# A two-block decoder kernel: gain times x formed ahead of each norm's scale, a merge by bank, rotary additions by head group, first weights in halves

## The edit

- The product of `x` and the norm's gain is formed before the reciprocal root is there, in four pieces `XG` that lie in `sq` and `h` (by ScalarE, for norm 0 by VectorE). Behind the root VectorE multiplies the pieces by `rn`, the first one in two single tiles, ScalarE only rounds (and adds the shift), and VectorE subtracts. The second ScalarE pass that formed shifted pairs is gone.
- The last chunk of the merge is taken two blocks of columns at a time, and its first bank is released at half.
- The rotary query's four additions are four stages of their own, at four places of the list.
- The first weight chunk comes in two DMAs, is split in two halves, and TensorE waits for the second half midway.
- In the projection before norm 3 the VectorE split that stood behind `odo1` is moved behind the last sum of squares.

```diff
-                c(name, split=name != "odo2")
-                if name == "odo2":
+                held = name in ("odo1", "odo2")
+                c(name, split=not held)
+                if held:
                     st_("high", name)
                 if pair > behind:
                     st_("sumsq", (i, behind))
                     behind += 1
                 if BY[name]["last"]:
                     st_("square", (i, pair)), st_("square_add", (i, pair))
+                    if i < 8 and pair < 3:
+                        st_("xg", (i, pair))
                     pair += 1
                 if after is not None:
                     after()
             st_("sumsq", (i, 3))
+            if i == 3:
+                st_("low", "odo1")
...
-            c(f"uqr{l}"), c(f"uqn{l}"), st_("qrot", l), c(f"u{l}1"), c(f"uk{l}"), st_("pool", l), c(f"uv{l}")
+            c(f"uqr{l}"), c(f"uqn{l}"), st_("qrot", l), c(f"u{l}1"), st_("qadd", (l, 0)), c(f"uk{l}")
+            st_("qadd", (l, 1)), st_("pool", l), c(f"uv{l}")
...
+                if n < 2:
+                    st_("qadd", (l, n + 2))
...
+        XG = (sq[0], sq[1], h[:, 4:6, :], h[:, 2:4, :])
...
+                if n == 0:
+                    sp.dma_start(raw[0][:, 0:w // 2], stream[0:w * P].rearrange("(p w) -> p w", p=P)[:, 0:w // 2])\
+                        .then_inc(S["first_in"], 16)
+                    sp.dma_start(raw[0][:, w // 2:w], stream[0:w * P].rearrange("(p w) -> p w", p=P)[:, w // 2:w])\
+                        .then_inc(raw_in[0], 16)
+                    continue
...
+                        if n == 0 and at == len(turns) // 2:
+                            pe.wait_ge(S["low_ready"], 1)
...
+                    elif name.startswith("pa"):
+                        steps = [(k - rows[0], k, b) for two in (blocks[0:2], blocks[2:4]) for k in turns for b in two]
...
+                        if name.startswith("pa") and end and b == 1:
+                            mm.then_inc(S["merge_half"], 1)
...
+                if qt == 0 and hh < 4:
+                    pe.wait_ge(S["q_rope"], 4 * l + hh + 1)
...
+                act.wait_ge(S["first_in"], 16)
+                act.activation(high[0][:, 0:CHUNK // 2], raw[0][:, 0:CHUNK // 2], ACT.Copy).then_inc(S["first_half"], 1)
+
+            def times_gain(i, k):
+                g, _ = gain_and_shift(i)
+                return act.activation(XG[k // 2][:, k % 2, :], x[:, k, :], ACT.Copy, scale=g[:, k:k + 1])
+
+            def xg(a):
+                i, p = a
+                if i == 0:
+                    return
+                if p == 2:
+                    act.wait_ge(S["squares_added"], i + 1)
+                times_gain(i, 2 * p)
+                times_gain(i, 2 * p + 1).then_inc(S["xg_ready"], 1)
...
                     act.wait_ge(S["x_half"], i)
                     act.activation(h[:, 6, :], x[:, 6, :], ACT.Square).then_inc(S["square_half"], 1)
+                    if i < 8:
+                        times_gain(i, 6)
                     act.wait_ge(S["x_updated"], 4 * i)
                     act.activation(h[:, 7, :], x[:, 7, :], ACT.Square).then_inc(S["squares_ready"], 1)
+                    if i < 8:
+                        times_gain(i, 7).then_inc(S["xg_ready"], 1)
                     return
...
-                    g, shift = gain_and_shift(i)
-
-                    def scaled(dst, k):
+                    _, shift = gain_and_shift(i)
+
+                    def rounded(k, n):
+                        t = XG[k // 2][:, k % 2:k % 2 + n, :]
                         if shift is None:
-                            return act.activation(dst, h[:, k, :], ACT.Copy, scale=g[:, k:k + 1])
-                        return act.activation(dst, h[:, k, :], ACT.Identity, scale=g[:, k:k + 1], bias=shift[:, k:k + 1])
-
-                    for p in range(4):
+                            return act.activation(OH[:, k:k + n, :], t, ACT.Copy)
+                        return act.activation(OH[:, k, :], t[:, 0, :], ACT.Identity, bias=shift[:, k:k + 1])
+
+                    act.wait_ge(S["first_normed"], i + 1)
+                    rounded(0, 1).then_inc(S["first_high"], 1)
+                    act.wait_ge(S["normed"], 4 * i + 1)
+                    rounded(1, 1).then_inc(S["operand_high"], 1)
+                    for p in range(1, 4):
                         act.wait_ge(S["normed"], 4 * i + p + 1)
-                        ins = scaled(OH[:, 2 * p, :], 2 * p)
-                        if p == 0:
-                            ins.then_inc(S["first_high"], 1)
-                        scaled(OH[:, 2 * p + 1, :], 2 * p + 1).then_inc(S["operand_high"], 1)
-                        if shift is not None and p % 2:
-                            if p == 3:
-                                act.wait_ge(S["operand_low"], FILLS[f"n{i}"] + 2)
-                            scaled(sq[1][:, 0, :], 2 * p)
-                            scaled(sq[1][:, 1, :], 2 * p + 1).then_inc(S["act_shifted"], 1)
+                        if shift is None:
+                            ins = rounded(2 * p, 2)
+                        else:
+                            rounded(2 * p, 1)
+                            ins = rounded(2 * p + 1, 1)
+                        ins.then_inc(S["operand_high"], 1)
+                        if i == 0 and p == 1:
+                            high_upto(0)
...
+                    if p == 0:
+                        dve.wait_ge(S["gains_in"], 16)
+                    if p == 2:
+                        dve.wait_ge(S["squares_added"], 1)
+                    g, _ = gain_and_shift(0)
+                    for k in (2 * p, 2 * p + 1):
+                        ins = dve.tensor_scalar(XG[p][:, k % 2, :], x[:, k, :], g[:, k:k + 1], None, ALU.mult)
+                    ins.then_inc(S["xg_ready"], 1)
...
+                if name.startswith("pa") and name.endswith("1"):
+                    dve.wait_ge(S["merge_half"], int(name[2]) + 1)
...
+                        if i and i2:
+                            merged_low(l, p - 1)
+                            dve.wait_ge(S["products_done"], n + 1)
                         link(dve.scalar_tensor_tensor(out=zp, in0=zp, scalar=1.0, in1=ps[bank_of(ch, i)][:],
                                                       op0=ALU.add, op1=ALU.mult))
-                        if i:
+                        if i and not i2:
...
-                def times_rstd(p):
-                    dve.tensor_tensor(h[:, 2 * p:2 * p + 2, :], x[:, 2 * p:2 * p + 2, :],
-                                      rn[:].rearrange("p (a b) -> p a b", a=1).to_broadcast([P, 2, TOK]), ALU.mult)\
-                        .then_inc(S["normed"], 1)
-
-                def shifted(p):
-                    dve.wait_ge(S["normed"], 4 * i + p + 1)
-                    for k in (2 * p, 2 * p + 1):
-                        ins = dve.tensor_scalar(sq[0][:, k % 2, :], h[:, k, :], g[:, k:k + 1], shift[:, k:k + 1], ALU.mult,
-                                                ALU.add)
-                    ins.then_inc(S["dve_chain"], 1)
-                    chain[0] += 1
-                    marks[p] = chain[0]
+                _, shift = gain_and_shift(i)
+
+                def times_rstd(p, k=0, n=2):
+                    return dve.tensor_tensor(XG[p][:, k:k + n, :], XG[p][:, k:k + n, :],
+                                             rn[:].rearrange("p (a b) -> p a b", a=1).to_broadcast([P, n, TOK]), ALU.mult)
+
+                def pair(p):
+                    dve.wait_ge(S["xg_ready"], 4 * i + p + 1)
+                    if p == 0:
+                        times_rstd(0, 0, 1).then_inc(S["first_normed"], 1)
+                        times_rstd(0, 1, 1).then_inc(S["normed"], 1)
+                    else:
+                        times_rstd(p).then_inc(S["normed"], 1)
 
                 def low_of(p):
                     dve.wait_ge(S["operand_high"], FILLS[f"n{i}"] + p + 1)
                     if shift is None:
+                        ins = dve.tensor_tensor(OL[:, 2 * p:2 * p + 2, :], XG[p][:, 0:2, :], OH[:, 2 * p:2 * p + 2, :],
+                                                ALU.subtract)
+                    else:
                         for k in (2 * p, 2 * p + 1):
-                            ins = dve.scalar_tensor_tensor(out=OL[:, k, :], in0=h[:, k, :], scalar=g[:, k:k + 1],
-                                                           in1=OH[:, k, :], op0=ALU.mult, op1=ALU.subtract)
-                    else:
-                        if p % 2:
-                            dve.wait_ge(S["act_shifted"], 2 * (i - 4) + p // 2 + 1)
-                        else:
-                            dve.wait_ge(S["dve_chain"], marks[p])
-                        ins = dve.tensor_tensor(OL[:, 2 * p:2 * p + 2, :], sq[p % 2][:], OH[:, 2 * p:2 * p + 2, :],
-                                                ALU.subtract)
+                            ins = dve.scalar_tensor_tensor(out=OL[:, k, :], in0=XG[p][:, k % 2, :], scalar=shift[:, k:k + 1],
```

(78 more changed lines are left out.)

5 lines of the change are left out of this document (2 added, 3 removed).

## The program it belongs to

```python
def rmsnorm(x, g):
    return x * rsqrt(mean(x * x, -1) + EPS) * g

for i in range(2):                      # first block, norms 0 to 3
    h = rmsnorm(x, norm_mix[i])
    x = x + (even_mixer(h) if i == 0 else odd_mixer(h))   # attention of several kinds
    x = x + conv_ffn(rmsnorm(x, norm_ffn[i]))
for l in range(2):                      # second block, norms 4 to 7
    h = rmsnorm(x, ln1_g[l]) * (1.0 + sc1) + sh1
    u_pool, c_q, c_kv, k_rope, gz_a, gz_b = split(h @ w_in[l])
    y_a = pool_mixer(u_pool) @ p_pool[l]
    y_b = mla(c_q, c_kv, k_rope) @ p_attn[l]   # q and k have a rotary part: x*cos + rot(x)*sin
    merged = sigmoid(gz_a) * y_a + sigmoid(gz_b) * y_b
    x = x + g1 * (merged @ w_out[l])
    h2 = rmsnorm(x, ln2_g[l]) * (1.0 + sc2) + sh2
    x = x + g2 * (square(relu(h2 @ w_ff1[l])) @ w_ff2[l])
return rmsnorm(x, final_g)              # norm 8
```

## Baseline

| | |
|---|---|
| time, median of 3 runs | 1390.67 us (1380.75 to 1391.52) |
| time of the profiled execution | 1387.88 us, its span 1386.1 us |
| TensorE matmul busy | 1332.0 us, 96% |
| VectorE busy | 988.4 us, 71% |
| ScalarE busy | 724.8 us, 52% |
| GpSimd busy | 322.7 us, 23% |
| chain that ended last | TensorE 82%, VectorE 10%, ScalarE 4%, issue 3%, DMA 1% |
| granted TensorE clock, whole run | 0.994 of full |
| granted clock in 490 to 499 us / 717 to 732 us | 0.81 / 0.93 |

### Its profile

One profiled execution on the slowest core, in us unless ns is written; L12 is line 12 of the kernel. 1 busy time (PEld: TensorE's weight loads), 2 busy tenths in 40 slices (PEclk: granted clock), 3 DMA queues, 4 the chain that ended last, 5 costly groups with the idle time before them and its releaser, 6 DMA issues.

```text
span 1386.1 us, 25586 instructions
## 1 busy us (share of the span) xinstructions
PE 1332.0 (96%) x10934; PEld 1292.1 (93%) x10934; DVE 988.4 (71%) x1217; ACT 724.8 (52%) x915; POOL 322.7 (23%) x165
## 2 busy tenths in 40 slices
PE   6999999999999989999999999999999999999997
PEld 6889999999999989999889988999989898899997
DVE  5874799975566589998666766999766777743443
ACT  5646655544565366554554545544345464555431
POOL 5000054510000015540024001773001500177200
PEclk9999999999999999999999999999999999999999
DMA  8333666675555447777344445889834443555550
GB/s 289 122 129 109 272 244 243 256 267 207 180 185 183 143 165 265 278 277 245 122 172 160 153 163 213 293 306 349 346 122 167 161 159 123 178 189 200 193 183 31
DMA packets 40721, 278.72 MB, mean 201 GB/s; under 512 B 4640, under 2 KB 5152, under 8 KB 8992
## 3 DMA queue, kind: packets, MB, share of 16 engines
q1 hardware_dynamic: 33552, 226.23, 45.6%
q10 hardware_dynamic: 7056, 50.86, 10.1%
HBM read 276.02 MB, written 1.05 MB: 200 GB/s over the span
## 4 chain that ended last, share of the span: by engine, by line
PE 82%; DVE 10%; ACT 4%; issue 3%; DMA 1%; SPq 0%; DVEq 0%; ACTq 0%
PE bank L813 22%; PE bank L814 22%; PE bank L815 22%; DVE low L1490 3%; PE bank L781 2%; PE bank L774 1%; ACT high L1118 1%; PE bank L775 1%; PE bank L793 1%; PE bank L795 1%; PE bank L794 1%; PE bank L854 1%; DMA raw<-stream 1%; DVE h L1638 1%; PE bank L1084 1%
## 5 line engine op out<-in xcount | busy, mean ns | idle before, releaser
L1490 DVE TENSOR_TENSOR low<-raw,high 128x2048 fp32r<-128x2048 f32 (+3 forms) x223 | 500.7, 2249 | 209.6 <-ACT high L1118 208.9
L813 PE MATMUL bank<-op_high,low 128*128 128x256 f32 (+2 forms) x1928 | 547.3, 284 | 6.8 <-DVE low L1490 6.8
L815 PE MATMUL bank<-op_high,high 128*128 128x256 f32 (+2 forms) x1928 | 539.8, 280 | 0.0
L814 PE MATMUL bank<-op_low,high 128*128 128x256 f32 (+2 forms) x1928 | 539.7, 280 | 0.0
L1118 ACT ACTIVATE high<-raw 128x2048 fp32r<-128x2048 f32 (+3 forms) x223 | 407.6, 1829 | 162.4 <-PE bank L815 148.2
L813 PEld LDWEIGHTS bank<-op_high,low 128*128 128x128 f32 (+2 forms) x1928 | 363.4, 188 | 12.2 <-DVE low L1490 7.9
L815 PEld LDWEIGHTS bank<-op_high,high 128*128 128x128 f32 (+2 forms) x1928 | 365.5, 190 | 0.2
L814 PEld LDWEIGHTS bank<-op_low,high 128*128 128x128 f32 (+2 forms) x1928 | 362.3, 188 | 2.8 <-issue 2.2
L813 PE MATMUL bank<-act_high,low 128*128 128x256 f32 x864 | 241.8, 280 | 0.4 <-DVE low L1490 0.4
L814 PE MATMUL bank<-act_low,high 128*128 128x256 f32 x864 | 241.2, 279 | 0.0
L815 PE MATMUL bank<-act_high,high 128*128 128x256 f32 x864 | 240.8, 279 | 0.0
(11 more groups left out here) (292 smaller groups left out, 1776.0 us busy)
## 6 DMA issues: line engine op xcount, KB each, us to landing
raw<-stream SPq DMA_DIRECT2D x198, 1024.0 KB, 5.0
adaw<-ada ACTq DMA_DIRECT2D x28, 1024.0 KB, 6.7
adax<-ada ACTq DMA_DIRECT2D x20, 1024.0 KB, 5.3
raw<-stream SPq DMA_DIRECT2D x10, 768.0 KB, 5.8
raw<-stream SPq DMA_DIRECT2D x8, 512.0 KB, 3.5
raw<-stream SPq DMA_DIRECT2D x2, 640.0 KB, 3.9
x<-xT SPq DMA_DIRECT2D x2, 512.0 KB, 4.2
out<-h SPq DMA_DIRECT2D x1, 1024.0 KB, 3.9
```

The costliest lines, as they stand in the source:

```text
L813: pe.matmul(o, wl[:, w], oh[:, k, :], start=one, stop=False, skip_group_check=True)
L814: pe.matmul(o, wh[:, w], ol[:, k, :], start=False, stop=False, skip_group_check=True)
L815: mm = pe.matmul(o, wh[:, w], oh[:, k, :], start=False, stop=end, skip_group_check=True)
L1490: dve.tensor_tensor(low[m % SPLIT][:, 0:w], raw[m % RAW][:, 0:w], high[m % SPLIT][:, 0:w], ALU.subtract).then_inc(S["low_ready"], 1)
```

## On the chip

Run time went down by 1.2%.

| | before | after |
|---|---|---|
| time, median (lowest to highest) | 1387.68 us (1380.75 to 1391.52, 4 runs) | 1372.01 us (1364.96 to 1372.56, 4 runs) |
| ratio, with 95% interval | | 0.9876 (0.9841 to 0.991) |
| profiled execution: time, span | 1387.88, 1386.1 us | 1372.37, 1370.6 us |
| granted clock, whole run | 0.994 | 0.995 |

The change made the kernel faster by 1.2%, with an interval of 0.9 to 1.6%. The median lies within the predicted range, 5 us under the predicted 1377 us.

The account below looks back on a forecast made before the run. TensorE, busy 96% of the span, was taken as the bound, so only its waits could be saved: 6 + 4.5 + 3 + 2 us made 15.5, of which about 14 was kept, giving 1377 us, range 1366 to 1388.

Parts of the forecast that it names:

- Rotary part and odd projection: In both layers' rotary parts and the projection: spreading the additions removes most weight low-part waits and the clock dip, 6 us.
- most of the 7.2 us of waits for a weight's low part goes: Rotary part and odd projection: these waits, in four places, the longest 2.8 us, should mostly go with additions spread out.
- The dip of the clock: Rotary part and odd projection: the clock's dip to 0.93 behind the weight wait should go, within the 6 us.
- Norms: At the norms: little of 4.8 us before the first product goes; ending 4.0 us of low-operand waits gives 3 us.
- ScalarE's extra product ahead of the root: Norms: 0.42 us between the last two squares, costing about what the shorter first multiplication returns.
- the low operand: Norms: 4.0 us of TensorE waits for it end with the doubled ScalarE pass, giving 3 us.
- Start: First weights: with half a chunk to round and subtract, the ten first matmuls start 2 us earlier.
- Merge: Merge: of 5.6 us of waits for the rounded operand, release by bank saves 4.5 us.
- the merge's work hides under half a chunk: Merge: released by bank, its work is covered by half a chunk, saving 4.5 us.
- The allowance: Whole kernel: some of the 15.5 us sum comes back as waits elsewhere, so about 14 us is kept.
- The strongest other way: Whole kernel: gain products delay eight norms, moved additions hit attention, only start and merge pay; 1388 us; within 1%: 0.46.

## Afterwards

### Why the prediction was right, and where a step missed

The main cause of the gain is that TensorE, which is busy for 96% of the span and sets the end, stands still or runs at the lower clock for less time: 15.4 of the 15.7 us between the two traces are waits and what the clock loses behind them. This is counted from the gaps between the starts of the same matmuls in two traces, and so are the losses below unless a time is named. The largest single part are the rotary additions. With these alone put back together in one place, the two rotary stretches lost 6.4 us: in each layer TensorE's wait there was 2.86 us in place of 1.27 us (1.6 us), and behind it 16 matmuls came 213 ns apart in place of 113 (1.6 us), at a granted clock of 0.61 in 718 to 722 us in place of 1.00. The norms follow with 6.0 us, the halved first weights with 2.1 us, uncertain by about 1 us, the moved split at norm 3 with 0.8 to 1.5 us; the merge takes 1.2 us away. Together 14.1 to 14.8 us; the measured medians fell from 1387.68 to 1372.01 us.

- **Rotary part and odd projection, 6 us forecast: right, slightly small, and partly by luck.** They measured 6.4 us and 0.8 to 1.5 us. The reading was that VectorE has no spare time there and that the additions stand ahead of a split that TensorE needs; spread over four places they are still as long, up to 1.84 us, but the split is no longer behind them. The step that most of the 7.2 us of waits for a weight's low part goes did not hold as a sum. Only two of the four waits, 2.8 us each, lay in the rotary parts; the other two, 1.1 and 0.4 us, lay in the second FFN. And behind the two long ones stood waits of 1.3 us for ScalarE's `mv`, so that 3.2 us went and not 5.6. The dip of the clock, which the forecast named without a size, brought the other 3.2 us. The Trainium skill, page "SBUF — State Buffer", section "Who interferes with whom", says that a VectorE instruction with two SBUF inputs contends with a GpSimd instruction that reads SBUF. The trace agrees: the same addition took 1.84 us beside GpSimd's sums and 0.68 us behind them. Not every instruction beside the sums was slower: the split of a weight chunk at 1059.67 us kept its 2.29 us, where one beside them in the kernel before took 3.02 us.
- **Norms, 3 us forecast: the direction was right, the size half of what it was.** With the norms alone put back, 6.0 us were lost, 5.6 of them at the four norms with a shift. One step was that ScalarE's extra product ahead of the root costs about what the shorter first multiplication returns. That held on balance, though not at each norm: the first product came 0.4 us sooner at all four, 1.4 us in all, and at norms 5 and 7, where the last two tiles of `x` arrive together, the squares and sums ahead of it took 0.8 us longer, 1.6 us in all. At norms 4 and 6 the last tile arrives late enough for the extra product to run ahead of it. So norms 4 and 6 gained 1.8 us each, norms 5 and 7 0.9 and 1.0 us. The mis-sized term is the low operand: 3 us forecast from waits listed with 4.0 us, and 5.6 us measured, 1.4 us at each norm. The list counts idle time only behind the 0.28 us of a matmul, where the next one would have started after 0.12 us, and leaves out the slow matmul behind each wait. What pays is the removed second ScalarE pass of 1.1 us ahead of the last low operand.
- **Start, 2 us forecast: right.** The ten matmuls that run ahead of the first products began 2.15 us earlier (11.71 against 13.86 us); with the first weights alone taken whole again the kernel lost 3.6 us at the start and, after 1.5 us came back in the first attention, 2.1 us up to the first long stretch. That 1.5 us also came and went between kernels whose start is the same, so how much lasts is known to about 1 us.
- **Merge, 4.5 us forecast: wrong, and the step that failed.** The step was that, released by bank, the merge's work hides under half a chunk. It took TensorE's wait for the merged operand to begin with the release of the bank. But VectorE reads the released bank only 3 us after the whole chunk is done, as it is still at the first chunk's merge and at a weight split of 2.29 us, which waits for ScalarE in turn. With the old order alone put back the kernel won 1.2 us. With that weight split moved out of the way the wait for the operand fell from 3.4 to 0.2 us a layer and came back at once as a wait of 2.6 us for the split, with a dip of the clock behind it that cost 1.7 and 1.5 us. It is VectorE's work in this stretch, not the release, that TensorE waits for.
- **The allowance.** The forecast kept 14 of 15.5 us for waits that come back. The missing 5.7 us of the merge (4.5 forecast, 1.2 lost) were nearly made up by 3 us more than forecast at the norms and 1.2 to 1.9 us more at the projection and rotary part. That the sum was close is luck: errors met, and not each term was right. The time came out 5 us under the predicted 1377 us mostly because the kernel before measured 1387.68 us, 3 us under the 1390.67 us from which the forecast had started.
- **The strongest other way, 1388 us,** had one true element, the extra product in the way of the squares (0.8 us at two norms), and one false: the moved additions did not bring a wait into the attention steps, where the count shows no difference from 745 to 805 us.

### What to carry to other kernels

Where an engine's queue is full, move the work that nobody needs yet behind the work that the bottleneck engine needs next: this gave 6.4 us without removing one instruction, half of it because the clock no longer fell behind the shorter wait. Do not take a wait's listed length for its worth: another wait may stand right behind it (2.9 us became 1.3 us, not nothing), the clock may fall behind it, and a short wait costs more than the list says (4.0 us listed were worth 5.6 us). Before you release a buffer earlier, look in the consumer's timeline at when it first touches the buffer; if it gets there without a wait, later than the old release, an earlier one gives nothing. When steps of 1 to 3 us are judged in a run of 1,400 us whose runs spread by 10, compare the gaps between the same instructions of two traces, stretch by stretch.

### What the runs showed of the hardware

The matmul stream has two pitches at the same granted clock. Windows on TensorE of the changed kernel (us, busy, number of matmuls, granted clock, DMA share, GB/s), and then of the kernel with the rotary additions put back together, whose instructions are the same up to about 700 us:

```profile
520.00:610.00 90.00, 90.00 (x767) 1.00 0.73 271
```

```profile
520.00:610.00 90.00, 90.00 (x796) 1.00 0.74 277
```

In 200 to 300 us both have 885 matmuls. But in the 90 us shown there are 767 matmuls in one and 796 in the other, 117 against 113 ns each, with the same code and clock 1.00 in both. In these traces most changes of the pitch fall where TensorE has waited, at a norm for instance; then it often stays for over 100 us. What decides it these runs do not show, and it was not tried. Over the whole run it was worth from 0.9 us lost to 11.3 us gained between traces of nearly the same kernel, which is the size of the spread between runs of one kernel (7.6 us for the change, 16.6 us for the one with the rotary additions together). It also feeds back: where the pitch was fast in the second FFN, the waits there were 0.7 to 2.0 us longer, as VectorE then kept up less well. The Trainium skill, page "TensorE: Matmul & The Clock Gate", section "Back-to-back issue gap", gives N / 2.4 + 2.5 ns at the full clock as the gap of a matmul by itself, and says that in a stream of weight loads and matmuls both set the spacing. For 256 columns the formula makes an estimate of 109 ns, below both measured pitches of this stream, and the measurements decide.

The granted clock has two levels here, 2.4 and 1.2 GHz, at which these matmuls come every 113 to 118 ns and every 213 ns. With the rotary additions together it fell to the lower one behind the waits of 2.9 us, after some ten matmuls at the upper level, and stayed there for 16 matmuls; that cost 1.6 us each, as much as the wait itself was longer. It also fell behind the 2.3 us at norm 3 in the kernel before (0.81 in 490 to 499 us) and behind the 2.6 us at both merges of the kernel with the weight split moved behind the merges. It did not fall behind the waits of up to 2.3 us at the changed kernel's merges (1.00 in 785 to 810 and 1138 to 1162 us), but behind the same wait of 2.3 us, with the same code, it did in the kernel that has only the weight split ahead of norm 3 back in its old place, at the first layer's merge and not at the second's:

```profile
804.00:808.00 4.00, 3.91 (x21) 0.57 0.43 180
```

So the length of one wait alone does not tell whether the clock falls. In the rotary parts it did in both layers of both kernels with the additions together, and in none of the six others.
